# A hybrid decoder layer on eight cores: the second norm applied behind the next product, and a first load in steps

## The chip, the cores and the metric

One Trainium2 chip, one kernel on its eight cores. Each core holds a copy of all weights in HBM and works on its own tokens; nothing is sent between cores. The metric is device time in microseconds of the slowest core. The engines are TensorE (PE), VectorE (DVE), ScalarE (ACT), GpSimd (POOL) and SyncE (SP, which issues the transfers here).

## The reference

```python
def swiglu(x, wg, wu, wd):
    return (jax.nn.silu(x @ wg) * (x @ wu)) @ wd

def trunk_layer(x, attend, conv_prev, w_in_l, conv_w_l, w_out_l, wg_l, wu_l, wd_l, g_l, b_l):
    x = layer_norm(DN_ALPHA * x + 0.5 * swiglu(x, wg_l[0], wu_l[0], wd_l[0]), g_l[0], b_l[0])
    y, ks, vs, cs = token_mixer(x, attend, conv_prev, w_in_l, conv_w_l, w_out_l)
    x = layer_norm(DN_ALPHA * x + y, g_l[1], b_l[1])
    x = layer_norm(DN_ALPHA * x + 0.5 * swiglu(x, wg_l[1], wu_l[1], wd_l[1]), g_l[2], b_l[2])
```

All is float32. The model width is 1024 (8 tiles of 128), the hidden width 2816 (11 groups of 256). `layer_norm` is (x - mean) * rstd * g + b over the 1024 features of a token. The mixer joins windowed attention and a gated short convolution and ends in `w_out`.

## The kernel before

**Stages.** A core has 64 new prompt tokens and 4 sample tokens (68 in all), and 128 earlier ones that it needs for keys and values: 196 columns. The first feed-forward layer runs on all 196 (units `g`, `u` of group j, then the units `d`), the first norm follows, then the projections (`wi`), attention and convolution, `W_out` (four units, `wo`), the second norm, and the second feed-forward layer on 68 tokens (G, U, D of groups 0 to 10), then the last norm.

**Weights.** All weights are cut into 79 units of 1 MB, read in one order into a ring of eight raw buffers. A product has to be near float32, so each weight and each activation is split: ScalarE copies a raw half unit into a rounded high part (`weight_hi`, L846), VectorE subtracts to get the low part (`weight_lo`, L1138), both in rings of five units. In the second layer the weights stream past: `moving` (L520 to L522) makes three products, high by high, low by high, high by low, with the tokens as the stationary operand. In the first, the weights are stationary (`stationary`, L514 and L516: a pair of matmuls, 392 and 196 columns). Each engine runs a written-out list in program order, tied to the others by semaphores. SyncE loads unit n when unit n - 8 has been split. In the second layer's loop ScalarE and VectorE split unit m + 4 (`AHEAD`) in turn m, ahead of the turn's own work on rows: turn G0 splits D0 and then takes the Silu of group 0, turn U0 multiplies the hidden rows of group 0 (`h_rows`, L1468).

**The start.** Units 0 and 1 (g and u of group 0) come in quarters of 256 KB, in the order of their columns, and x in four transfers of two tiles each (`load_x`); `gate_up` (L524) takes the eight tiles of one column block, then the next, so that all of x is wanted within the first quarter of unit 0. Nine filler matmuls (`keep_busy`, L605) run ahead.

**The second norm.** The rows of `W_out` and of the residual (`residual_rows`, added through an identity matrix) gather in two banks, 68 tokens by 512 features each. VectorE takes their statistics (`row_statistics`, L1407), ScalarE the deviation, then both scale one half each into `z_rows` (L1427, L1086). TensorE fills the time with 11 fillers, transposes `z_rows` twice, once for each reader (`row_norm`, L738), and runs 2 more fillers. ScalarE scales and shifts each transposed tile by g and b into the high part `x2_hi` (L1093), VectorE does the same into `x2_t` (L1441) and subtracts to `x2_lo` (L1434). `gate_up_rows` takes G0 as the low parts come. The hidden rows go through the transposes at L800 (`hidden_transposes`), a high copy (L1105) and a low part (L1453) to the D unit; on TensorE the order is G0, U0, G1, hidden transposes of group 0, U1, D0, G2, and so on.

## Time and profile before

| | us |
|---|---|
| median of 3 runs (lowest, highest) | 327.08 (326.44, 327.12) |
| the profiled execution | 327.27 |
| its span on the slowest core (core 4) | 325.2 |
| spans of the eight cores | 323.5 to 325.2 |
| busy on the slowest core: TensorE, VectorE, ScalarE | 310.7, 255.5, 217.6 |

The span runs from the first to the last instruction of the core. A busy engine is one with an instruction under way; matmuls overlap, so the pace of TensorE is read from starts that follow one another, not from durations. "[0.28 <-DVE w_lo L1138]" at the end of a row is idle time ahead of it and what ended that. "x4" in a row joins four instructions of one line.

### The profile page before, as it was taken

Reading aid. Unit: us, or ns where it says so; the run is one execution under the profiler, and the core shown is the slowest. Engines: PE = TensorE matmul, PEld = TensorE weight load, DVE = VectorE, ACT = ScalarE, POOL = GpSimd, SP = SyncE. Lnnn points to the kernel's source line nnn. Section 1 sums busy time; section 2 is a strip of 40 time slices with the busy share of each in tenths; the row PEclk is TensorE's granted clock in tenths of the full one; section 3 lists DMA queues with packets and bytes.
Section 4 is the critical chain, followed back from the end, with each engine's and each line's share of the span. In section 5 each row is a group of like instructions: output and inputs, shape, how many; then the busy total and the mean of one; then the engine's idle time right before and its main releaser. Section 6 shows DMA issues by size and latency. Waiting matters only on the chain.

```text
span 325.2 us, 5382 instructions; the slowest of 8 cores (323.5 to 325.2 us)
## 1 busy us (share of the span) xinstructions
PE 310.7 (96%) x2161; PEld 287.8 (89%) x2161; DVE 255.5 (79%) x335; ACT 217.6 (67%) x331; POOL 8.1 (2%) x18
## 2 busy tenths in 40 slices
PE   6799999999999999999999999999999999999990
PEld 6799999999999999999999897679878898888860
DVE  2568988677778885876688899989999878888623
ACT  4558787556665684566477998949977767777420
POOL 0000000000002000010120000000000000000000
PEclk9599999999999999999999999999999999999996
DMA  7999999999517999999730969996999999996001
GB/s 165 325 328 340 343 302 315 345 345 311 168 64 233 318 341 340 315 333 386 236 106 9 321 209 321 313 321 203 328 331 342 346 335 336 334 350 220 30 0 34
DMA packets 16208, 86.47 MB, mean 266 GB/s; under 512 B 2596, under 2 KB 5100, under 8 KB 6260
## 3 DMA queue, kind: packets, MB, share of 16 engines
q1 hardware_dynamic: 16184, 86.14, 79.6%
q8 instruction: 17, 0.28, 0.4%
q14 instruction: 7, 0.06, 0.1%
HBM read 84.98 MB, written 1.15 MB: 265 GB/s over the span
## 4 chain that ended last, share of the span: by engine, by line
PE 83%; DVE 8%; ACT 3%; DMA 2%; issue 1%; SPq 1%; POOL 0%; DVEq 0%; ACTq 0%
PE banks L514 32%; PE banks L516 14%; PE banks L520 11%; PE banks L521 11%; PE banks L522 11%; DVE w_lo L1138 4%; ACT w_hi L846 2%; DMA x_res<-in_x_t 2%; PE banks L605 1%; DVE z_rows L1489 0%; DVE z_rows L1484 0%; PE banks L715 0%; PE banks L800 0%; PE banks L738 0%; PE banks L714 0%
## 5 line engine op out<-in xcount | busy, mean ns | idle before, releaser
L1138 DVE TENSOR_TENSOR w_lo<-w_raw,w_hi 128x1024 fp32r<-128x1024 f32 x154 | 183.9, 1227 | 26.6 <-ACT w_hi L846 25.4
L846 ACT ACTIVATE w_hi<-w_raw 128x1024 fp32r<-128x1024 f32 x154 | 155.9, 1051 | 31.2 <-PE banks L516 15.7
L514 PE MATMUL banks<-x_split,w_hi 128*128 128x392 f32 (+1 forms) x368 | 110.5, 371 | 3.1 <-DVE x_split L1194 2.1
L516 PE MATMUL banks<-x_split,w_lo 128*128 128x196 f32 (+1 forms) x368 | 94.0, 256 | 0.0
L514 PEld LDWEIGHTS banks<-x_split,w_hi 128*128 128x128 f32 x368 | 70.6, 192 | 4.5 <-DVE x_split L1194 2.6
L516 PEld LDWEIGHTS banks<-x_split,w_lo 128*128 128x128 f32 x368 | 71.8, 195 | 0.0
L520 PE MATMUL banks<-w_hi,x_hi 128*68 128x256 f32 (+1 forms) x240 | 67.9, 283 | 0.4 <-DVE x_lo L1292 0.4
L522 PE MATMUL banks<-w_hi,x_lo 128*68 128x256 f32 (+1 forms) x240 | 67.4, 281 | 0.0
L521 PE MATMUL banks<-w_lo,x_hi 128*68 128x256 f32 (+1 forms) x240 | 67.2, 280 | 0.0
L514 PE MATMUL banks<-h_hl,w_hi 128*128 128x392 f32 x176 | 51.4, 364 | 0.0
L516 PE MATMUL banks<-h_hl,w_lo 128*128 128x196 f32 x176 | 44.6, 253 | 0.0
L520 PEld LDWEIGHTS banks<-w_hi,x_hi 128*68 128x68 f32 (+1 forms) x240 | 33.3, 139 | 2.0 <-issue 0.8
L521 PEld LDWEIGHTS banks<-w_lo,x_hi 128*68 128x68 f32 (+1 forms) x240 | 33.3, 139 | 0.7
L516 PEld LDWEIGHTS banks<-h_hl,w_lo 128*128 128x128 f32 x176 | 33.7, 191 | 0.0
L522 PEld LDWEIGHTS banks<-w_hi,x_lo 128*68 128x68 f32 (+1 forms) x240 | 33.2, 138 | 0.0
L514 PEld LDWEIGHTS banks<-h_hl,w_hi 128*128 128x128 f32 x176 | 33.1, 188 | 0.0
L520 PE MATMUL banks<-w_hi,h_hi 128*68 128x512 f32 x44 | 17.4, 396 | 0.4 <-DVE h_lo L1453 0.4
L521 PE MATMUL banks<-w_lo,h_hi 128*68 128x512 f32 x44 | 17.4, 395 | 0.0
L522 PE MATMUL banks<-w_hi,h_lo 128*68 128x512 f32 x44 | 17.2, 392 | 0.0
L863 ACT ACTIVATE part_b<-banks 128x392 f32<-128x392 f32 x11 | 5.4, 492 | 13.1 <-PE banks L516 13.1
L853 ACT ACTIVATE part_b<-banks 128x392 f32<-128x392 f32 x11 | 5.4, 490 | 9.7 <-PE banks L516 9.7
L1148 DVE TENSOR_TENSOR banks<-banks,part_b 128x392 f32<-128x392 f32 x11 | 6.3, 571 | 6.7 <-ACT part_b L863 6.7
(183 smaller groups left out, 243.1 us busy)
## 6 DMA issues: line engine op xcount, KB each, us to landing
w_raw<-in_weights SPq DMA_DIRECT2D x77, 1024.0 KB, 14.3
w_raw<-in_weights SPq DMA_DIRECT2D x8, 256.0 KB, 7.9
x_res<-in_x_t SPq DMA_DIRECT2D x4, 196.0 KB, 5.3
norm_rows<-in_last_norm SPq DMA_DIRECT2D x1, 544.0 KB
bias_dram<-bias_row SPq DMA_DIRECT2D x1, 512.0 KB
bias<-bias_dram SPq DMA_DIRECT2D x4, 96.0 KB
out_y<-z_rows SPq DMA_DIRECT2D x2, 136.0 KB
out_u<-u_sb SPq DMA_DIRECT2D x1, 144.0 KB
```

Of the source, the lines that this page charges most:

```text
L514: nc.tensor.matmul(out[:, 0:2 * w], part(w_hi, n, at), both, start=start, stop=False)
L516: return nc.tensor.matmul(out[:, 0:w], part(w_lo, n, at), hi, start=False, stop=stop)
L520: nc.tensor.matmul(out, x_hi, part(w_hi, n, at, width), start=start, stop=False)
L521: nc.tensor.matmul(out, x_hi, part(w_lo, n, at, width), start=False, stop=False)
L522: return nc.tensor.matmul(out, x_lo, part(w_hi, n, at, width), start=False, stop=stop)
L605: nc.tensor.matmul(bank[:, b, 0:P], mean_of[:, :], mean_of[:, :], start=True, stop=True)
L846: nc.scalar.activation(w_hi[:, n % SLOTS, at], raw(n)[:, at], ACT.Copy).then_inc(hi_ready, 1)
L853: nc.scalar.activation(part_b[:, 0], bank[:, gate_banks(j), T1:2 * T1], ACT.Copy).then_inc(gate_b, 1)
L863: nc.scalar.activation(part_b[:, 1], bank[:, up_banks(j), T1:2 * T1], ACT.Copy).then_inc(up_b, 1)
L1138: nc.vector.tensor_tensor(w_lo[:, n % SLOTS, at], raw(n)[:, at], w_hi[:, n % SLOTS, at].bitcast(F32), ALU.subtract).then_inc(lo_dve, 1)
L1148: nc.vector.tensor_tensor(up, up, part_b[:, 1], ALU.add).then_inc(up_sum, 1)
```

## The change

**The norm behind the product.** For one token with raw row y, x2 @ W = rstd * (y*g) @ W - (mean*rstd) * (g @ W) + b @ W. So the raw rows, multiplied by g alone, are transposed and split as soon as a bank is complete, g and b are put beside them as columns 69 and 70 of the stationary operand, and G0 and U0 are multiplied by these 70 columns (`raw_half`, half of the features at a time). The 70 rows that come out are copied to SBUF, and a matmul in fp32 with a 70 by 68 matrix, diag(rstd) above -mean*rstd above ones (`norm_of`, transposed into `norm_t`), makes the 68 rows of the normed product (`fix`). The statistics, the scaling of `z_rows`, the transposes and x2 are still made, for G1 and what follows; x2's high part is now a copy of VectorE's result, and each tile is transposed once. `W_out`'s last two units are taken one bank at a time, so that the first bank is complete a half earlier. The fillers of the norm are gone. Gate and convolution of the second half move ahead of the splits of G0 and U0.

**The first units in steps.** Units 0 and 1 are laid out anew in DRAM: four half units of 512 KB, each with two tile rows of all four column blocks, g and u together. They come in turn with x's four pairs, the first half unit as two quarters, and unit 2 as two halves. `first_gate_up` runs four steps of eight tiles, with 1 and 2 fillers ahead of the first two.

The diff, cut to its core:

```diff
-FIRST_PIECES = (((0, KT // 2), (KT // 2, KT), (KT, KT + KT // 2), (KT + KT // 2, TILES)),
-                ((0, KT // 2), (KT // 2, KT), (KT, KT + KT // 2), (KT + KT // 2, TILES)))
-
-FIRST_QUARTERS = ((0, 0), (0, 1), (1, 0), (1, 1))
+FIRST_HALVES = 6
+STEPS = KT // 2
+FILLERS = (1, 2, 0, 0)
+STEP_TILES = [(n, i, k) for n in range(2) for i in range(2) for k in range(2)]
...
+        raw_split = x_split[:, 0:2 * KT * (OWN + 2)].rearrange("p (h k t) -> p h k t", h=2, k=KT)
+        raw_hi, raw_lo = raw_split[:, 0], raw_split[:, 1]
+        norm_of = sb("norm_of", [OWN, OWN + 2], F32)
+        norm_t = sb("norm_t", [OWN + 2, OWN], F32)
...
             load_x(0)
-            load_piece(0, 0)
-            load_x(1)
-            load_piece(0, 1)
-            load_x(2)
-            load_x(3)
-            load_piece(0, 2)
-            load_piece(0, 3)
-            for i in range(4):
-                load_piece(1, i)
-            for n in range(2, RAW + 1):
+            for q in range(2):
+                at = slice(q * HALF_UNIT // 2, (q + 1) * HALF_UNIT // 2)
+                src = bass.AP(tensor=weights.tensor, offset=q * HALF_UNIT // 2, ap=[[HALF_UNIT, P], [1, HALF_UNIT // 2]])
+                sp.dma_start(raw(0)[:, at], src).then_inc(halves_in[0] if q else quarter_in, 16)
+            for i in range(1, STEPS):
+                load_x(i)
+                load_half(i)
+            load_half(STEPS)
+            load_half(STEPS + 1)
...
+            def first_gate_up():
+
+                for step in range(STEPS):
+                    keep_busy(FILLERS[step], 7)
+                    pe.wait_ge(x_lo_done, step + 1)
+                    pe.wait_ge(first_lo, step + 1)
+                    for t, (n, i, k) in enumerate(STEP_TILES):
+                        if t == KT // 2:
+                            split_ready(step // 2, step % 2)
+                        k += 2 * step
+                        mm = stationary(bank[:, 2 * n + i, :], T1, step // 2, (step % 2 * KT + t) * P,
+                                        x_hl[:, k].rearrange("p h t -> p (h t)"), k == 0, k == KT - 1)
+                mm.then_inc(units_done, 2)
...
+            def raw_transposes(i):
+
+                pe.wait_ge(raw_rows_done, i + 1)
+                for c in range(4 * i, 4 * i + 4):
+                    tr = nc.tensor.transpose(bank[:, RAW_T[i], c % 4 * OWN:(c % 4 + 1) * OWN], z_rows[:, c * P:(c + 1) * P],
+                                             ident[0:OWN, 0:OWN])
+                tr.then_inc(raw_t_done, 1)
+
+            def raw_half(kind, i):
+                n = UNITS.index((kind, 0))
+                b = 0 if kind == "G" else 2
+                split_ready(n, i)
+                pe.wait_ge(raw_lo_done, i + 1)
+                for k in range(4 * i, 4 * i + 4):
+                    mm = moving(bank[0:OWN + 2, b, 0:2 * P], n, k * 2 * P, 2 * P, raw_hi[:, k, :], raw_lo[:, k, :], k == 0, k == KT - 1)
+                if i:
+                    mm.then_inc(units_done, 1)
+
             def row_norm():
 
+                pe.wait_ge(norm_of_done, 1)
+                nc.tensor.transpose(bank[0:OWN + 2, NORM_T, 0:OWN], norm_of[:, :], ident[0:OWN, 0:OWN]).then_inc(norm_t_done, 1)
                 for c in range(KT):
-                    if c % 2 == 0:
-                        pe.wait_ge((z_done, z_act)[c // 4], c % 4 // 2 + 1)
-
-                    for banks in (ZT_DVE, ZT_ACT):
-                        tr = nc.tensor.transpose(zt(banks, c), z_rows[:, c * P:(c + 1) * P], ident[0:OWN, 0:OWN])
-                    if c + 1 in ZT_FROM:
+                    if c % 4 == 0:
+                        pe.wait_ge((z_done, z_act)[c // 4], 1)
+                    tr = nc.tensor.transpose(zt(c), z_rows[:, c * P:(c + 1) * P], ident[0:OWN, 0:OWN])
+                    if c % 4 == 3:
                         tr.then_inc(zt_done, 1)
+
+            def fix(i):
+
+                pe.wait_ge(norm_copied, 1)
+                pe.wait_ge(sums_copied, i + 1)
+                nc.tensor.matmul(bank[0:OWN, 2 * i, 0:2 * P], norm_t[:, :], gate_rows[:, i, :], start=True, stop=True).then_inc(fixed, 1)
...
+            for u in range(2):
                 if u == 0:
                     pe.wait_ge(gated_lo, 1)
                 if u == 1:
                     gate_transposes(1)
                     pe.wait_ge(att_lo, 3)
+                split_ready(U_WO + u, 0)
+                split_ready(U_WO + u, 1)
+                for t in range(2):
+                    for half in range(2):
+                        mm = out_part(u, t, half)
                 mm.then_inc(units_done, 1)
-            keep_busy(11, ZT_DVE[2])
+
+            split_ready(U_WO + 2, 0)
+            split_ready(U_WO + 2, 1)
+            out_part(2, 0, 0)
+            out_part(2, 1, 0)
+            residual_rows(0, HALF_TILES[0])
+            pe.wait_ge(gated_lo, 2)
+            split_ready(U_WO + 3, 0)
+            split_ready(U_WO + 3, 1)
+            out_part(3, 0, 0)
+            out_part(3, 1, 0).then_inc(y_done, 1)
+            out_part(2, 0, 1)
+            out_part(2, 1, 1)
+            residual_rows(0, HALF_TILES[1])
+            raw_transposes(0)
+            out_part(3, 0, 1)
+            out_part(3, 1, 1).then_inc(units_done, 2)
+            raw_half("G", 0)
+            raw_transposes(1)
+            raw_half("U", 0)
+            raw_half("G", 1)
             row_norm()
-            keep_busy(2, Y_BANKS[0][1])
+            raw_half("U", 1)
+            fix(0)
+            fix(1)
...
             for j in range(GROUPS + 1):
-                if j < GROUPS:
+                if 0 < j < GROUPS:
                     gate_up_rows("G", j)
                 if 0 < j < GROUPS:
                     hidden_transposes(j - 1)
-                if j < GROUPS:
+                if 0 < j < GROUPS:
                     gate_up_rows("U", j)
...
+            for i in range(STEPS):
+                x_high(i)
+                act.wait_ge(halves_in[i] if i else quarter_in, 16)
+                quarter_hi(i, 0, first_hi)
+                if i == 0:
+                    act.wait_ge(halves_in[0], 16)
+                quarter_hi(i, 1, hi_ready)
+            for i in range(STEPS, FIRST_HALVES):
+                act.wait_ge(halves_in[i], 16)
+                weight_hi_half(i // 2, i % 2)
+            for n in range(FIRST_HALVES // 2, LEAD):
+                weight_hi(n)
...
             weight_hi(U_BG + 1 + AHEAD)
             weight_hi(U_WO + AHEAD)
+            gated_part(1)
             weight_hi(U_WO + 1 + AHEAD)
             nc.scalar.activation(warm[:, 0:1], eps[:, 0:1], ACT.Sqrt)
-            gated_part(1)
 
...
+            def raw_rows(i):
+                act.wait_ge(y_done, 1) if i == 0 else act.wait_ge(units_done, U_G2)
+                nc.scalar.activation(z_rows[:, i * HALF_D:(i + 1) * HALF_D], bank[0:OWN, Y_BANKS[0][i], :], ACT.Copy).then_inc(raw_rows_done, 1)
+
+            def raw_high(i):
+                act.wait_ge(raw_gained, i + 1)
+                nc.scalar.activation(raw_hi[:, HALF_TILES[i], 0:OWN], x2_t[:, HALF_TILES[i], :], ACT.Copy).then_inc(raw_hi_done, 1)
+
+            raw_rows(0)
+            weight_hi_half_in_turn(U_WO + 2 + AHEAD, 0)
+            raw_high(0)
+            raw_rows(1)
+            weight_hi_half_in_turn(U_WO + 2 + AHEAD, 1)
             row_deviation(0)
-
+            raw_high(1)
             act.wait_ge(row_shift_done, 1)
-            for i in range(2):
-                at = slice(i * 2 * P, (i + 1) * 2 * P)
-                nc.scalar.activation(z_rows[:, HALF_D + at.start:HALF_D + at.stop], bank[0:OWN, Y_BANKS[0][1], at], ACT.Identity,
-                                     bias=row_std[:, 2:3], scale=row_std[:, 1:2]).then_inc(z_act, 1)
-
-            for c in range(KT):
-                if c in ZT_FROM:
-                    act.wait_ge(zt_done, ZT_FROM.index(c) + 1)
-                w = KT + c
-                hi = nc.scalar.activation(x2_hi[:, c, :], zt(ZT_ACT, c), ACT.Identity, bias=coef[:, B0 + w:B0 + w + 1],
-                                          scale=coef[:, G0 + w:G0 + w + 1])
-                if c % 2:
-                    hi.then_inc(x2_hi_done, 1)
+            nc.scalar.activation(z_rows[:, HALF_D:D_MODEL], z_rows[:, HALF_D:D_MODEL], ACT.Identity,
+                                 bias=norm_of[:, OWN:OWN + 1], scale=row_std[:, 1:2]).then_inc(z_act, 1)
+            act.wait_ge(norm_t_done, 1)
+            nc.scalar.activation(norm_t[:, :], bank[0:OWN + 2, NORM_T, 0:OWN], ACT.Copy).then_inc(norm_copied, 1)
+
+            def raw_sums(i):
+
+                act.wait_ge(units_done, U_G2 + i + 1)
+                nc.scalar.activation(gate_rows[:, i, :], bank[0:OWN + 2, 2 * i, 0:2 * P], ACT.Copy).then_inc(sums_copied, 1)
+
+            raw_sums(0)
+            nc.scalar.activation(warm[:, 1:2], eps[:, 0:1], ACT.Silu)
+            for i in range(KT // 2):
+                if i == 2:
+                    raw_sums(1)
+                act.wait_ge(x2_dve, i + 1)
+                nc.scalar.activation(x2_hi[:, 2 * i:2 * i + 2, :], x2_t[:, 2 * i:2 * i + 2, :], ACT.Copy).then_inc(x2_hi_done, 1)
             weight_hi(U_G2 - 1 + AHEAD)
-            nc.scalar.activation(warm[:, 1:2], eps[:, 0:1], ACT.Silu)
...
+                    act.wait_ge(fixed, 1) if j == 0 else act.wait_ge(units_done, m + 1)
...
             weight_lo(U_BG + 1 + AHEAD)
-            weight_lo(U_WO + AHEAD)
-            weight_lo_half(U_WO + 1 + AHEAD, 0)
             convolve(1)
             gate(1)
-            weight_lo_half(U_WO + 1 + AHEAD, 1)
-            weight_lo_half(U_WO + 2 + AHEAD, 0)
-
-            def row_statistics(L, i, last_unit):
-
-                dve.wait_ge(y_done, L + 1) if i == 0 else dve.wait_ge(units_done, last_unit + 1)
-                nc.vector.bn_stats(row_stats[:, i, :], bank[0:OWN, Y_BANKS[L][i], :]).then_inc(stats_done, 1)
+            weight_lo(U_WO + AHEAD)
+            weight_lo(U_WO + 1 + AHEAD)
...
+            def raw_statistics(i):
+
+                dve.wait_ge(raw_rows_done, i + 1)
+                nc.vector.bn_stats(row_stats[:, i, :], z_rows[:, i * HALF_D:(i + 1) * HALF_D]).then_inc(stats_done, 1)
+
+            def raw_gain(i):
+                dve.wait_ge(raw_t_done, i + 1)
+                nc.vector.tensor_tensor(x2_t[:, HALF_TILES[i], :], raw_t(i),
+                                        per_tile(G0 + KT, OWN, HALF_TILES[i]), ALU.mult).then_inc(raw_gained, 1)
+
+            def raw_low(i):
+                dve.wait_ge(raw_gained, i + 1)
+                dve.wait_ge(raw_hi_done, i + 1)
+                nc.vector.tensor_tensor(raw_lo[:, HALF_TILES[i], 0:OWN], x2_t[:, HALF_TILES[i], :],
+                                        raw_hi[:, HALF_TILES[i], 0:OWN].bitcast(F32), ALU.subtract).then_inc(raw_lo_done, 1)
+
+            nc.vector.memset(norm_of[:, OWN + 1:OWN + 2], 1.0)
+            raw_statistics(0)
+            raw_gain(0)
+            raw_low(0)
+            weight_lo_half(U_WO + 2 + AHEAD, 0)
+            raw_statistics(1)
             row_mean(0)
+            raw_gain(1)
             row_inverse(0)
-
-            nc.vector.tensor_scalar(row_std[:, 2:3], row_mv[:, 0:1], row_std[:, 1:2], -1.0, ALU.mult, ALU.mult).then_inc(row_shift_done, 1)
-            for i in range(2):
-                at = slice(i * 2 * P, (i + 1) * 2 * P)
-                nc.vector.tensor_scalar(z_rows[:, at], bank[0:OWN, Y_BANKS[0][0], at], row_mv[:, 0:1], row_std[:, 1:2],
-                                        ALU.subtract, ALU.mult).then_inc(z_done, 1)
+            nc.vector.tensor_scalar(norm_of[:, OWN:OWN + 1], row_mv[:, 0:1], row_std[:, 1:2], -1.0, ALU.mult, ALU.mult
+                                    ).then_inc(row_shift_done, 1)
+            raw_low(1)
+            nc.vector.tensor_scalar(norm_of[:, 0:OWN], ident[0:OWN, 0:OWN], row_std[:, 1:2], None, ALU.mult).then_inc(norm_of_done, 1)
+            nc.vector.tensor_scalar(z_rows[:, 0:HALF_D], z_rows[:, 0:HALF_D], row_mv[:, 0:1], row_std[:, 1:2],
+                                    ALU.subtract, ALU.mult).then_inc(z_done, 1)
+            weight_lo_half(U_WO + 2 + AHEAD, 1)
...
+                    dve.wait_ge(fixed, 2) if j == 0 else dve.wait_ge(units_done, m + 1)
```

## Rows read from the trace of the kernel before

**Rows 1.** Windows: us, busy PE PEld DVE ACT POOL (count), clock, DMA, GB/s.

```profile
5.00:8.30 3.30, 1.85 (x10) 1.19 (x9) 1.81 (x3) 1.56 (x3) 0.00 (x0) 1.00 0.92 233
8.50:15.00 6.50, 5.04 (x19) 5.04 (x20) 3.35 (x6) 3.79 (x7) 0.00 (x0) 0.50 1.05 317
...
20.00:30.00 10.00, 9.96 (x69) 9.72 (x68) 8.52 (x10) 6.97 (x10) 0.00 (x0) 1.00 0.99 327
...
230.00:241.00 11.00, 10.61 (x80) 9.26 (x79) 11.00 (x13) 10.14 (x14) 0.00 (x0) 1.00 0.99 320
```

**Rows 2.** Waits view, TensorE, whole span: us in total, times, longest.

```profile
PE banks L514 <- DVE x_split L1194: 2.1, 2, 1.7
...
PE banks L520 <- DVE h_lo L1453: 0.4, 1, 0.4
```

**Rows 3.** Timeline of ScalarE, 0 to 22 us: start, duration, instruction, [idle before].

```profile
4.77 0.63 ACT L894 ACTIVATE w_hi<-w_raw 128x512 fp32r<-128x512 f32 x1 [0.55 <-DMA w_raw<-in_weights]
...
15.49 0.63 ACT L894 ACTIVATE w_hi<-w_raw 128x512 fp32r<-128x512 f32 x1
18.43 2.01 ACT L846 ACTIVATE w_hi<-w_raw 128x1024 fp32r<-128x1024 f32 x2 [2.31 <-DMA w_raw<-in_weights]
21.18 1.06 ACT L846 ACTIVATE w_hi<-w_raw 128x1024 fp32r<-128x1024 f32 x1 [0.73 <-DMA w_raw<-in_weights]
```

**Rows 4.** Timeline of TensorE, 0 to 22 us.

```profile
6.18 0.45 PE L514 MATMUL banks<-x_split,w_hi 128*128 128x392 f32 x1 [0.98 <-DVE w_lo L1199]
...
12.24 0.58 PE L514 MATMUL banks<-x_split,w_hi 128*128 128x392 f32 x1
...
12.78 0.58 PE L514 MATMUL banks<-x_split,w_hi 128*128 128x392 f32 x1
...
15.36 0.36 PE L514 MATMUL banks<-x_split,w_hi 128*128 128x392 f32 x1
...
15.65 0.36 PE L514 MATMUL banks<-x_split,w_hi 128*128 128x392 f32 x1
...
20.81 0.45 PE L514 MATMUL banks<-x_split,w_hi 128*128 128x392 f32 x1
```

**Rows 5.** Timeline of TensorE, 213 to 229 us (the second norm).

```profile
216.17 2.62 PE L605 MATMUL banks<-mean_of 128*128 128x128 f32 x22
218.62 1.37 PE L738 MATMUL banks<-ident,z_rows 68*128 68x68 f32 x16
219.83 0.66 PE L605 MATMUL banks<-mean_of 128*128 128x128 f32 x4
220.30 0.31 PE L520 MATMUL banks<-w_hi,x_hi 128*68 128x256 f32 x1
...
228.84 0.29 PE L800 MATMUL banks<-ident,h_rows 68*128 68x68 f32 x2
...
228.93 0.31 PE L520 MATMUL banks<-w_hi,x_hi 128*68 128x256 f32 x1
```

**Rows 6.** Timeline of VectorE, 218 to 229 us.

```profile
219.09 0.86 DVE L1441 TENSOR_SCALAR x_t<-banks,coef 128x68 f32<-128x68 f32 x3
...
222.18 3.49 DVE L1138 TENSOR_TENSOR w_lo<-w_raw,w_hi 128x1024 fp32r<-128x1024 f32 x3
...
228.25 0.41 DVE L1468 SCALAR_TENSOR_TENSOR h_rows<-banks,silu_rows 68x256 f32<-68x256 f32 x1
```

**Rows 7.** Timeline of ScalarE, 223 to 225 us.

```profile
223.50 1.28 ACT L1098 ACT_TABLE_LOAD   x1
224.79 0.20 ACT L1098 ACTIVATE warm<-eps 128x1 f32<-128x1 f32 x1
```

**Rows 8.** Timeline of TensorE, 200 to 202 us: the nearest matmul in fp32.

```profile
200.98 0.70 PE L715 MATMUL banks<-p_t,v_tok 64*128 64x256 f32 x2
201.60 0.70 PE L714 MATMUL banks<-p_t,v_tok 128*128 128x256 f32 x2
```

**Rows 9.** Timeline of ScalarE, 198.8 us: the nearest copy out of a bank.

```profile
198.83 0.57 ACT L1043 ACTIVATE p_t<-banks 128x512 f32<-128x512 f32 x1
```

More of the change, by code:

```diff
@@ L720, in attended, with residual_rows @@
                                  start=False, stop=True).then_inc(att_done, 1)
-            def residual_rows(L):
+            def residual_rows(L, tiles):
                 pe.wait_ge(ident_done, 1)
-                for c in range(KT):
+                for c in range(tiles.start, tiles.stop):
                     out = bank[0:OWN, Y_BANKS[L][c // 4], (c % 4) * P:(c % 4 + 1) * P]
@@ L757, in _, with out_part @@
             attended()
-            for u, tiles in enumerate(WO_UNITS):
-                n = U_WO + u
+            def out_part(u, t, half):
+                tile = WO_UNITS[u][t]
+                return moving(bank[0:OWN, Y_BANKS[0][half], :], U_WO + u, t * D_MODEL + half * HALF_D, HALF_D, mix_hi[:, tile, :],
+                              mix_lo[:, tile, :], u == 0 and t == 0, u == 3 and t == 1)
+            for u in range(2):
                 if u == 0:
@@ L789, in gate_up_rows @@
                         split_ready(n, k // 4)
[L790 removed]
+                    if j == 1 and kind == "G" and k % 2 == 0:
                         pe.wait_ge(x2_lo_done, k // 2 + 1)
@@ L1475, in _ @@
                     hidden_low(GROUPS - 1)
-            row_statistics(1, 0, LAST)
-            row_statistics(1, 1, LAST)
+            for i in range(2):
+                dve.wait_ge(y_done, 2) if i == 0 else dve.wait_ge(units_done, LAST + 1)
+                nc.vector.bn_stats(row_stats[:, i, :], bank[0:OWN, Y_BANKS[1][i], :]).then_inc(stats_done, 1)
             row_mean(1)
@@ L1568, in weight_stream @@
             unit = wide[kind][:, :, i].transpose(1, 0, 2)
-        unit = unit.reshape(P, TILES * P)
-        if n < len(FIRST_PIECES):
-            out[n] = np.concatenate([unit[:, t0 * P:t1 * P].reshape(-1) for t0, t1 in FIRST_PIECES[n]]).reshape(P, TILES * P)
-        else:
-            out[n] = unit
+        out[n] = unit.reshape(P, TILES * P)
+    pair = out[0:2].reshape(2, P, 2, STEPS, 2, P)
+    out[0:2] = pair.transpose(3, 1, 0, 2, 4, 5).reshape(2, 2, P, HALF_UNIT).transpose(0, 2, 1, 3).reshape(2, P, TILES * P)
+    halves = out[0:FIRST_HALVES // 2].reshape(FIRST_HALVES // 2, P, 2, HALF_UNIT)
+    out[0:FIRST_HALVES // 2] = halves.transpose(0, 2, 1, 3).reshape(FIRST_HALVES // 2, P, TILES * P)
     return out
```

149 lines of the change are left out of this document (62 added, 87 removed).

## The prediction, made before the change was run

> **What bounds the kernel now.** I read the windows view first, then TensorE's waits, then the timeline of each engine at the two places that the change touches. In the windows [rows 1] TensorE is busy nearly without a break from 20 us on, so time can be won only where it works on nothing useful, and there are two such places. The first is the start. TensorE's first real product stands at 6.18 and the third weight unit begins at 20.81 [rows 4]. The 64 matmuls of the first two units need 32 pairs at 0.29 us, 9.3 us, when the clock is full, so 5.3 of these 14.6 us are lost. The waits [rows 2] name 2.1 us for the split of x, and the clock takes the rest: between 8.5 and 15.0 us it was granted at half (1.2 GHz instead of 2.4) [rows 1], after stretches in which TensorE stood, and a pair then took 0.54 instead of 0.29 us [rows 4]. Behind the waits are the loads [rows 3]: ScalarE takes the first weight piece at 4.77, the last piece of unit 1 at 15.49, unit 2 at 18.43 and unit 3 at 21.18. The second place is the second norm: from 216.17 to 220.30 TensorE runs 26 filler rows and 16 transposes [rows 5], 4.1 us with no product of a weight in it.
>
> The reader should also see who is late just after that norm. TensorE runs on from 220.30 without a wait, but only just: VectorE delivers the hidden rows of group 0 at 228.25 + 0.41 = 228.66 [rows 6], and their transposes on TensorE start at 228.84, in turn [rows 5]. From 230 to 241 VectorE is busy 11.00 of 11.00 us [rows 1], and TensorE's only wait after the start is one of 0.4 us for it [rows 2]. So at this place VectorE is as near to the limit as TensorE.
>
> **The start.** The loads keep their bytes: x is 784 KB and the first two units are 2048 KB. The order changes: x tile pair by tile pair, each with the half unit of both matrices that belongs to it, in nine transfers instead of twelve, and unit 2 in two instead of one. SyncE issues two fewer; nothing else stands in its queue there. The products of gate and up run as four steps of 8 pairs, so a step needs 0.29 x 8 = 2.3 us of TensorE. The trace does not show transfers of 512 KB, so I bound their rate by the rows on either side. From 4.77 to 15.49 us 2380 KB came, 227 GB/s; between 20 and 30 us, with whole units, it is 327 GB/s [rows 1, 3]. At the slow rate the last half lands at 15.5 as now, its two quarters take 0.63 us each on ScalarE [rows 3] and about as much on VectorE, the last step begins at about 17, and with a half clock until 15 TensorE leaves the first two units at 20.0. At the fast rate the last half lands at 4.77 + 2380 KB / 327 GB/s = 12.2 us, the loads lead, and TensorE is the limit: 6.2, a wait of 0.8 ahead of step 1, 9.3 of work, and about 1.1 more for a stretch at half clock, 17.4. Against 20.8 that is a gain of 0.8 to 3.4 us. I take 2.0, near the middle, as 512 KB lies between 256 KB and 1 MB. The three fillers cost about 0.7 us inside waits that are longer. If the clock stays at half for longer than before, the gain falls to 0; that is the outer end. From unit 2 on TensorE has no gap [rows 1], and unit 3, which at its present 21.18 is split by 23.5, comes in time for a TensorE that reaches it near 23. So what is won here lasts.
>
> **The norm on TensorE.** Removed: 13 fillers and 8 duplicate transposes. Added: 8 transposes of the raw rows, one of the small matrix, and two corrections with 70 rows, in fp32. A transpose is 0.076 us (16 from 218.62 to 219.83 [rows 5]), a correction 0.62 (an fp32 matmul over 64 rows and 256 columns starts at 200.98, the next one at 201.60 [rows 8]). The four raw half products are the old first two units, 48 matmuls of 0.119 us (72 from 220.30 to 228.84 [rows 5]), 5.7 us. From 216.2: 17 transposes 1.3, products 5.7, corrections 1.25, some 0.3 of wait for the first split of the raw rows (copy 0.57 [rows 9], transposes 0.3, gain, high and low part some 0.4 each, with 2.8 us of W_out's last half products to hide them). G1 so starts at about 224.7, where before it stood 48 matmuls behind 220.30, at 226.0. TensorE alone gains 1.3 us.
>
> **The norm on VectorE and ScalarE.** Here the step fails, I think. The hidden rows of group 0 still stand behind the same work in VectorE's program order: eight scalings and four low parts of x2, then the splits of U1 and D0 (four halves), then the product. Added ahead of them are two gains, two low parts, a scaled identity and, on ScalarE, two copies of raw rows, two high parts, two copies of sums and one of the small matrix. Chain: x2 needs the transposes of the normed rows, which TensorE now runs after three of the raw halves: 216.2 + 0.3 (raw transposes) + 0.3 (wait) + 3 x 1.42 + 0.7 (transposes) = 221.7. The twelve x2 instructions took 3.1 us before (219.09 to 222.18 [rows 6]); now the high part is a ScalarE copy of what VectorE makes, and ScalarE first has the Silu table to load (1.28 + 0.2 [rows 7]), which I put at 0.6 more: 225.4. ScalarE turns to U1 only then, so VectorE waits 0.7 for its first half: 226.1. Four halves at 1.135 us (three from 222.18 in 3.4 [rows 6]) end at 230.7, the product at 231.1, and U1 on TensorE starts behind the hidden transposes at 231.3. Before, it began at 228.93, just behind 228.84 [rows 5]. That is 2.4 us **later**, although TensorE was ready 1.3 us earlier. TensorE finishes G1 at 224.7 + 2.85 = 227.5 and stands for 3.6 us. Bounds: if gains and low parts cost a third less and no ping-pong is lost, 1.0 later; if each is dearer by half, 3.2.
>
> **The clock after that stand.** No stand this long occurs after the start, so the trace shows its price only there: in 5.0 to 8.3 us TensorE was busy 1.85 of 3.30, and then the clock was half for 6.5 us and more [rows 1]. If the same follows 231, up to 6.5 us run at 0.54 for 0.29, and 6.5 x (1 - 0.29 / 0.54) = 3.0 us are lost; if it does not fall, or falls while TensorE stands, 0. I take 1.5, the middle, as part of the half-clock time will lie in the stand itself. The Trainium skill ("TensorE: Matmul & The Clock Gate", section on the HAM clock gate) says that "the default state is throttled, and activity releases the throttle"; by it the stand would bring the half clock with near certainty, and the sum would move toward the 3.0 end. The row at the start agrees with it; no row after the start tests it.
>
> **The smaller parts.** The gains and biases of the raw split are four instructions of 128 x 8 in the projection stage, beside weights that are split ahead; if that cover were gone they cost some 0.3 us once. Gate and convolution of the second half move ahead of two weight units on VectorE: nine small instructions, by estimate 1.5 us of delay for the splits of G0 and U0, which TensorE wants from 216 and 218 on; in return it no longer waits for that gate ahead of its fourth W_out unit (up to 0.3 us, about what the first four raw transposes cost). The loads into those two buffers go out as much later, for units that are eight units, over 20 us, away. The corrections' copies are counted in the chain.
>
> **Sum.** -2.0 (start) + 2.4 (stand) + 1.5 (clock) = +1.9 us. The profiled execution took 327.27 us (span 325.2 and 2.1 around it), 0.2 above the median 327.08, so 329.2 on its own scale and 329.0 on that of the runs.
>
> **Rivals.** (a) *Loads lead and the clock holds*: start -3.4, stand +2.4, clock 0: -1.0, 326.1 us. For it: 327 GB/s is shown with large transfers, and fillers stand in the early gaps. Against: the first 15 us moved less with the engines as busy, and a gap after 227 is far longer than those at the start. It decides at a start gain above 2.4 with no half clock after 231. (b) *VectorE keeps pace*: the product for group 0 is not late, TensorE's own 1.3 comes through, no stand: -3.3, 323.8. For it: the old chain had ScalarE and VectorE waiting for each other too. Against: VectorE's 11.00 of 11.00, and every added instruction lies ahead of that product. (c) *The start gives nothing*: bytes land as before and the low clock stays: 0 + 2.4 + 1.5 = +3.9, 331.0. (d) *The change does not do what it says*: the raw products start no earlier than the normed ones did and the loads are no faster; 327.1.
>
> **How the numbers follow.** Forecast 0.50 (its own range 327.6 to 330.6), (a) 0.17, (b) 0.10, (c) 0.18, (d) 0.05. A difference under 0.2%, 0.65 us, is what a measurement of this kernel can't tell from none. Faster: most of (a) 0.11 and (b) 0.10. Same: the rest of (a) 0.06, (d) 0.05, an edge of the forecast 0.03. Slower: 0.47 and (c) 0.18. The range leaves out (b) and what lies beyond the dear bounds: 325.2 to 332.0.
>
> **What would show it.** Start: the third unit's first matmul at 18 to 20 us. Norm: G1's first matmul near 222.7 (224.7 less the start's gain); then, in TensorE's waits, one of 3 to 4 us of the hidden transposes for VectorE's hidden rows; behind it a stretch of half clock. No such wait, or a third unit before 17.5, would make the forecast wrong.

## The result, and the profile after

The changed kernel takes 329.8 us, against 327.1: a ratio of 1.0088, interval 1.0070 to 1.0106. It is **slower by 0.9%**, 2.9 us by the ratio (2.3 to 3.5). In many executions some cores were granted a lower clock over long stretches, whatever the kernel; two of the changed kernel's six (338.1 and 338.8 us) are left out above for it, rows of such cores are not used, and where a whole time carries it (338 to 343 us in some runs below) single stretches of the other cores are compared. The median of all six is 330.6, the number from which the expectations of experiments 2 to 4 count; the profile is that of the 338.8.

The spans of the four cores of that profile that can be compared (the eight of before: 323.5 to 325.2 us), with the mean granted clock:

```profile
core 0: 327.8 us, clock 0.985
core 1: 325.7 us, clock 0.980
...
core 4: 326.7 us, clock 0.984
core 5: 326.3 us, clock 0.985
```

Core 4 first, the core of all rows ahead of the prediction. TensorE's waits (us in total, times, longest):

```profile
PE banks L871 <- DVE h_rows L1565: 3.6, 1, 3.6
PE banks L531 <- DVE w_lo L1291: 2.3, 2, 1.6
...
PE banks L791 <- ACT gate_rows L1181: 0.5, 1, 0.5
```

The reader is to see that the waits of the start, 2.1 us for the split of x [rows 2] and 1.0 for that of weights (L514, `w_lo` L1199), became 2.3 for the split of weights, and that a new wait of 3.6 us stands on top: TensorE stands idle for it, and below it is called the stand. TensorE's timeline shows where:

```profile
9.38 0.70 PE L531 MATMUL banks<-x_split,w_hi 128*128 128x392 f32 x1 [1.56 <-DVE w_lo L1291]
...
19.49 0.37 PE L531 MATMUL banks<-x_split,w_hi 128*128 128x392 f32 x1
...
202.17 0.45 PE L537 MATMUL banks<-w_hi,mix_hi 128*68 128x512 f32 x1
...
215.18 0.31 PE L537 MATMUL banks<-w_hi,x_split 128*70 128x256 f32 x1 [0.30 <-DVE x_split L1507]
...
223.19 0.62 PE L791 MATMUL banks<-gate_rows,norm_t 70*68 70x256 f32 x2 [0.53 <-ACT gate_rows L1181]
223.46 0.47 PE L537 MATMUL banks<-w_hi,x_hi 128*68 128x256 f32 x1
...
226.34 0.28 PE L539 MATMUL banks<-w_hi,x_lo 128*68 128x256 f32 x1
230.24 0.34 PE L871 MATMUL banks<-ident,h_rows 68*128 68x68 f32 x2 [3.62 <-DVE h_rows L1565]
```

The third unit begins at 19.49 (20.81 before [rows 4]), W_out at 202.17 (203.53 before), the raw products at 215.18 (the normed ones before at 220.30 [rows 5]). The second correction stands behind a wait of 0.53 for the copy of its sums; its two records last 0.62 us, but G1 follows at 223.46, 0.27 behind its start, where the prediction took 0.62 from start to start [rows 8]. G1's last product starts at 226.34; then TensorE stands for 3.62 us. What it waits for, in VectorE's timeline:

```profile
220.61 1.38 DVE L1538 TENSOR_SCALAR x_t<-banks,coef 128x68 f32<-128x68 f32 x5 [0.35 <-PE banks L783]
222.61 0.30 DVE L1531 TENSOR_TENSOR x_lo<-x_t,x_hi 128x136 fp32r<-128x136 f32 x1 [0.62 <-ACT x_hi L1189]
...
224.28 0.30 DVE L1531 TENSOR_TENSOR x_lo<-x_t,x_hi 128x136 fp32r<-128x136 f32 x1 [0.18 <-ACT x_hi L1189]
225.22 4.63 DVE L1230 TENSOR_TENSOR w_lo<-w_raw,w_hi 128x1024 fp32r<-128x1024 f32 x4 [0.65 <-ACT w_hi L923]
229.77 0.41 DVE L1565 SCALAR_TENSOR_TENSOR h_rows<-banks,silu_rows 68x256 f32<-68x256 f32 x1
```

The scaling of x2 starts at 220.61 (219.09 before [rows 6]) although W_out began 1.36 earlier; VectorE then has four gaps, 0.35 + 0.62 + 0.18 + 0.65 = 1.80 us, where it waits for TensorE's transposes and for ScalarE's high parts; the splits end at 229.8, and the hidden rows follow. The clock (the column ahead of the DMA share), in the windows of core 4 and of core 0:

```profile
9.00:12.50 3.50, 3.12 (x13) 3.12 (x13) 2.57 (x5) 1.77 (x4) 0.00 (x0) 0.51 1.00 307
226.00:230.00 4.00, 0.62 (x6) 0.37 (x4) 4.00 (x5) 4.00 (x6) 0.00 (x0) 1.00 0.18 35
230.00:234.00 4.00, 3.76 (x21) 3.76 (x22) 4.00 (x6) 3.58 (x7) 0.00 (x0) 0.61 1.01 367
```

```profile
229.00:236.00 7.00, 5.33 (x26) 5.33 (x27) 7.00 (x9) 5.95 (x8) 0.00 (x0) 0.52 0.96 307
```

At the start core 4 is at half clock for 3.5 us (for 6.5 before [rows 1]). Behind the stand it is at half for most of 230 to 234 (mean 0.61), core 0 for all of 229 to 236 (0.52). VectorE is busy 4.00 of 4.00 in both of core 4's later windows.

For the comparison of all runs I read four places in each trace: the third unit's first product, W_out's first product, and from there to the hidden transposes of groups 0 and 2 and to TensorE's last product. From the third unit to W_out nearly every core takes 182.7 us (within 0.2; a load that came late made it 184 on one core of the fourth start run and one of the second run of experiment 5), and from W_out on cores of one kernel agree within some 0.1 us as long as the clock is full, so differences of 0.2 us can be read here that a whole time does not show. A dash stands where no core can be compared.

```
kernel                         third unit:   from W_out's first product to
                               mean, latest  transposes 0   2      last product
before                         20.4  20.8    25.32   43.04         112.4
after                          19.0  19.9    28.07   46.7 - 47.8   115.8 - 116.8
1, start alone (fourth run)    19.5  21.5    25.33   43.04         112.4
2, norm alone                  20.1  20.4    28.07   -             -
3, stand filled                18.8  19.6    28.07   45.87         114.9
4, rows first                  19.4  19.9    25.80   45.86         114.9
5, split early (second run)    19.2  19.8    24.66   44.73         113.7 - 113.9
```

### The profile page after: what moved, and what is told of

It is laid out like the page before. It is cut to its first block, busy times and chain, and to the rows that moved or that the text cites. A ratio compares the mean times of both kernels' runs of the same rounds, so it can differ in the third digit from the quotient of the medians.

```text
span 336.8 us, 5372 instructions; the slowest of 8 cores (325.7 to 336.8 us)
## 1 busy us (share of the span) xinstructions
PE 319.0 (95%) x2146; PEld 294.7 (88%) x2146; DVE 256.9 (76%) x342; ACT 218.5 (65%) x335; POOL 8.3 (2%) x18
## 4 chain that ended last, share of the span: by engine, by line
PE 83%; DVE 9%; ACT 3%; DMA 2%; issue 1%; SPq 1%; POOL 0%; DVEq 0%; ACTq 0%
PE banks L531 30%; PE banks L533 14%; PE banks L537 12%; PE banks L538 12%; PE banks L539 12%; DVE w_lo L1230 4%; DMA w_raw<-in_weights 2%; ACT w_hi L923 1%; PE banks L871 1%; DVE z_rows L1587 0%; DVE z_rows L1582 0%; ACT L1184 0%; PE banks L742 0%; PE banks L741 0%; PE banks L712 0%
## 5 line engine op out<-in xcount | busy, mean ns | idle before, releaser
L531 PE MATMUL banks<-x_split,w_hi 128*128 128x392 f32 (+1 forms) x368 | 109.3, 368 | 2.6 <-DVE w_lo L1291 2.6
L539 PE MATMUL banks<-w_hi,x_lo 128*68 128x256 f32 (+1 forms) x224 | 66.3, 296 | 0.0
L537 PEld LDWEIGHTS banks<-w_hi,x_hi 128*68 128x68 f32 (+1 forms) x224 | 34.2, 153 | 1.8 <-issue 0.8
L538 PEld LDWEIGHTS banks<-w_lo,x_hi 128*68 128x68 f32 (+1 forms) x224 | 34.2, 153 | 0.9
L539 PEld LDWEIGHTS banks<-w_hi,x_lo 128*68 128x68 f32 (+1 forms) x224 | 34.2, 153 | 0.0
L537 PE MATMUL banks<-w_hi,h_hi 128*68 128x512 f32 x44 | 18.9, 430 | 0.0
L539 PE MATMUL banks<-w_hi,h_lo 128*68 128x512 f32 x44 | 18.9, 430 | 0.0
L538 PE MATMUL banks<-w_lo,h_hi 128*68 128x512 f32 x44 | 18.9, 429 | 0.0
L1210 ACT ACTIVATE silu_rows<-banks 68x256 f32<-68x256 f32 x11 | 4.2, 378 | 14.0 <-PE banks L539 14.0
```

Source lines behind the costliest of these rows:

```text
L531: nc.tensor.matmul(out[:, 0:2 * w], part(w_hi, n, at), both, start=start, stop=False)
L537: nc.tensor.matmul(out, x_hi, part(w_hi, n, at, width), start=start, stop=False)
L538: nc.tensor.matmul(out, x_hi, part(w_lo, n, at, width), start=False, stop=False)
L539: return nc.tensor.matmul(out, x_lo, part(w_hi, n, at, width), start=False, stop=stop)
L1210: nc.scalar.activation(silu_rows[:, j % 2, :], bank[0:OWN, j % 2, 0:2 * P], ACT.Silu).then_inc(silu2_done, 1)
```

## The experiments

**1. The new start alone** (run four times). The loads, the splits and the four steps of the changed kernel in the kernel before; the norm stays as it was:

```diff
-            for i in range(4):
-                load_piece(1, i)
...
+            for i in range(1, STEPS):
+                load_x(i)
+                load_half(i)
...
+                if j == 0:
+                    first_gate_up()
+                    continue
```

> The kernel before with the new start alone (first load as two, first two units as one in four steps; the norm as before). Theory: the start saves about what the changed kernel's core 4 shows at the third unit (20.81 to 18.62), so the time is 327.1 - 2.0 = 325.1 us, between 324.5 and 326.0, and TensorE reaches the second norm some 2 us earlier on the slowest core. Rival: the earlier start is given back before the norm, because a split or a load is late there: 327.1.

The 18.62 in it is misread by six products: that core's third unit starts at 19.49. Measured: 338.4 us beside 340.0 on the same chip. On cores 4 to 7 the mean span over its runs is 324.0 against 325.0 of the kernel before, half of what was expected.

> The kernel of the first experiment (the new start alone) once more, on another chip. Theory: on the undisturbed cores of the first run the hidden transposes of group 0 stand at 226.1 to 227.4 against 227.9 to 228.8 in the kernel before, 1.4 us earlier, with nothing given back: 327.1 - 1.5 = 325.6 us, between 324.8 and 326.3. Rival: a core whose loads come late sets the time, as only the slowest counts: 326.8 or more, no change.

Measured: 340.7 beside 341.0, ratio 1.0001, interval 0.9969 to 1.0034: too wide to tell the theory from the rival.

> The new start alone a third time, for a comparison in which no core's clock is held down for long. By the traces so far the stretch from the third unit to W_out takes 182.7 us and that from W_out to the last product 112.4 us, the same as before, so only the slowest core's third unit counts: 19.9 us against 20.8. Theory: 327.1 - 0.9 = 326.2 us, between 325.4 and 326.6. Rival 1: the mean over the cores counts (19.0 against 20.4), 325.7 or less. Rival 2: no difference.

Measured: 339.1 beside 339.9; cores 4 to 7 again 324.0 against 325.1. In its profile one core began the third unit only at 21.68.

> The new start alone, for its total: W_out's first product on the slowest core stood at 202.6 in the changed kernel's profile and at 203.5 in that of the kernel before, and from there to the end the two take 112.4 us alike. Theory: 0.9 us less than before, 0.3%, between 0.1% and 0.6% less. Rival 1: a core whose loads are late (third unit at 21.7 us, as one had in the third run) sets the time, no difference or slower. Rival 2: the mean of the cores counts, 0.4% or more.

Measured: 326.5 us beside 327.2, ratio 0.9983, interval 0.9967 to 0.9999. The mean span over the cores fell by 1.1 us (324.1 to 323.0), that of the slowest core by 0.6 (325.1 to 324.5). The theory holds, and what rival 1 names is there too and keeps the gain small: in this profile core 6 begins the third unit at 21.46, core 5 at 18.48. Core 6, TensorE's timeline and its window behind it:

```profile
11.46 0.67 PE L514 MATMUL banks<-x_split,w_hi 128*128 128x392 f32 x1 [2.54 <-DVE w_lo L1206]
```

```profile
11.00:18.00 7.00, 6.54 (x25) 6.57 (x25) 5.23 (x9) 4.88 (x9) 0.00 (x0) 0.51 1.03 350
```

Core 5, the same window:

```profile
11.00:18.00 7.00, 6.78 (x47) 6.81 (x47) 5.02 (x9) 4.72 (x8) 0.00 (x0) 1.00 1.01 337
```

One wait of 2.54 us ahead of step 2, and core 6 gets half the clock for the next 7 us, 25 matmuls to core 5's 47. Which core that is changes from run to run, and the slowest core sets the time.

**2. The new norm alone.** The other half of the change, on the old start:

```diff
+            raw_half("G", 0)
+            raw_transposes(1)
+            raw_half("U", 0)
+            raw_half("G", 1)
             row_norm()
-            keep_busy(2, Y_BANKS[0][1])
+            raw_half("U", 1)
+            fix(0)
+            fix(1)
```

> The kernel before with the new norm alone (raw products, 70-row corrections, the moved gate and splits; the start as before). Theory: the whole loss and more is here, 330.6 + 2.0 = 332.6 us, between 331.0 and 333.5, with one stand of TensorE of about 3.6 us for the hidden rows of group 0 and half clock behind it. Rival 1: the norm costs little by itself and the stand appears only because TensorE comes earlier: 327 to 328 and a stand under 2 us. Rival 2: VectorE keeps pace, 325.8.

Measured: 342.4 us beside 340.0; cores 4 to 7 have a mean span of 328.8 against 325.0, the slowest of them 330.0 against 326.1: 3.7 to 3.9 more, the lower edge of the theory's 3.9 to 6.4. Core 1's waits, and the same window on core 1 and on core 4:

```profile
PE banks L861 <- DVE h_rows L1571: 3.6, 1, 3.6
```

```profile
229.00:236.00 7.00, 5.00 (x35) 4.23 (x36) 7.00 (x9) 6.58 (x10) 0.00 (x0) 1.00 0.93 298
```

```profile
229.00:236.00 7.00, 5.25 (x26) 5.25 (x27) 7.00 (x9) 6.04 (x8) 0.00 (x0) 0.51 1.02 318
```

The stand is there without the earlier start: 3.6 us on all eight cores, so both rivals fall. The whole loss is in the norm: the changed kernel's 2.9 us and the 0.6 to 1.0 that the start gained add up to 3.5 to 3.9. The clock fell to half at the stand on six cores, core 4 among them, and not on cores 1 and 2.

**3. The stand filled.** 14 products of no use ahead of the hidden transposes of group 0, nothing else:

```diff
+                if j == 1:
+                    keep_busy(14, 6)
                 if 0 < j < GROUPS:
                     hidden_transposes(j - 1)
```

> The changed kernel with 14 filler products on TensorE ahead of the hidden transposes of group 0, 14 x 0.22 = 3.1 us at full clock, inside the stand of 3.6. The stand stays, only the clock behind it is held. Theory: half clock after the stand (3.4 to 6.8 us of it by core) costs 1.5 to 3 us: 328.4 us, between 327.5 and 329.3, and no half clock between 226 and 237. Rival: after the stand VectorE sets the pace, so TensorE's clock costs nothing there: 330.6, with the half clock gone.

Measured: 340.3 us beside 340.0 in all; by stretches on cores 4 to 7:

```profile
226.07 3.29 PE L629 MATMUL banks<-mean_of 128*128 128x128 f32 x28
229.85 0.34 PE L871 MATMUL banks<-ident,h_rows 68*128 68x68 f32 x2 [0.49 <-DVE h_rows L1567]
```

```profile
229.00:236.00 7.00, 6.50 (x46) 5.18 (x45) 7.00 (x9) 6.58 (x9) 0.00 (x0) 1.00 0.97 329
```

The transposes start 28.07 behind W_out as without the fillers, the clock is 1.00, and the last product comes 114.88 behind W_out, not 115.8 to 116.8. So the half clock costs 0.9 us on core 4 and 1.7 to 2.0 on cores 0, 1 and 5, the rival (nothing) falls, and 2.5 us are lost with a full clock. The changed kernel was not run beside this one, so the 2.2 us expected in whole times are not shown; the stretches give 0.9 to 2.0 by core.

**4. The rows first.** ScalarE's silu and VectorE's hidden rows of group 0 ahead of the split of the first down unit:

```diff
-                weight_hi(m + AHEAD)
+                if (kind, j) != ("G", 0):
+                    weight_hi(m + AHEAD)
...
+                if (kind, j) == ("G", 0):
+                    weight_hi(m + AHEAD)
...
-                if not late_weights:
+                if not late_weights and (kind, j) != ("G", 0):
                     weight_lo(m + AHEAD)
...
                 if late_weights:
+                    weight_lo(m - 1 + AHEAD)
                     weight_lo(m + AHEAD)
```

> The changed kernel with the hidden rows of group 0 (and ScalarE's silu for them) ahead of the split of the first down unit instead of behind it. Theory: the stand of 3.6 us shrinks to about 1.5, but VectorE's work up to the second down unit is the same, so TensorE waits again for the splits that are late next (about 1.7 and 1.0 us); only the clock can gain: 329.0 us, between 327.8 and 330.0. Rival: the place of the hidden rows in the order is the whole loss; with 2.1 us less stand the time falls by 2 and the clock's share comes on top: 327 or less. Second rival: nothing, 330.6.

Measured: 339.1 us beside 340.0 in all; by stretches on core 4, its waits and a window:

```profile
PE banks L537 <- DVE h_lo L1553: 2.6, 2, 1.7
PE banks L871 <- DVE h_rows L1568: 1.4, 1, 1.4
```

```profile
224.00:246.00 22.00, 18.03 (x130) 15.10 (x129) 22.00 (x24) 19.19 (x24) 0.00 (x0) 1.00 0.81 276
```

The transposes of group 0 come 2.27 us earlier (25.80 behind W_out, not 28.07), but those of group 2 stand at 45.86 where they were at 45.87 in experiment 3, and the end is the same 114.9. The stand is only split up: 1.4 for the rows, 1.7 and 0.9 for the hidden low parts that stand behind the splits. VectorE is busy 22.00 of 22.00 us. Its queue is the bound, and the place of the rows in it is not; the rival falls. The clock stays full, as in experiment 3, so only the clock's share is gained, as the theory said.

**5. Half a split moved ahead as well** (run twice). On top of experiment 4, ScalarE's and VectorE's split of U1's first half go into the gaps of the norm:

```diff
+            weight_hi_half_in_turn(U_G2 - 1 + AHEAD, 0)
             act.wait_ge(norm_t_done, 1)
...
             weight_lo_half(U_WO + 2 + AHEAD, 1)
+            weight_lo_half(U_G2 - 1 + AHEAD, 0)
...
-            weight_lo(U_G2 - 1 + AHEAD)
+            weight_lo_half(U_G2 - 1 + AHEAD, 1)
```

> The kernel with the rows of group 0 first, and besides the split of the first half of U1 moved into the gaps that ScalarE and VectorE have in the norm (ScalarE's part ahead of the copy of the small matrix, VectorE's ahead of the eight scalings). Theory: what costs is that the splits of U1, D0 and G2 begin 3 us later behind the norm than before (225.2 against 222.2); one half of them (1.1 us) taken out of that queue gives 1.0 us against the kernel with the rows first alone, that is 327.4 us, between 326.6 and 328.2. Rival: VectorE's queue isn't the bound and the time is that of the kernel with the rows first, 328.4 or more.

Measured: 340.7 us beside 341.0, ratio 0.9979, interval 0.9948 to 1.0010: between 0.5% less and 0.1% more than the kernel before, where 0.1% more was expected; too wide to tell.

> The new start and the new norm with the hidden rows of group 0 and half a split moved ahead, for its total. By the traces so far, from W_out's first product to the end: 112.4 us in the kernel before, 114.9 with the rows first, 1.1 less than that here, 113.8; with 0.9 from the start on the slowest core that is 0.5 us more than before, 327.6, between 327.0 and 328.2, and 2.5 to 3 us less than the changed kernel. Rival: the clock falls in one of the shorter waits too, 329 or more.

Measured on the chip of the fourth start run: ratio 0.9982, interval 0.9965 to 0.9999, that is 326.6 us beside 327.2. On cores 2 to 5 W_out to the last product takes 113.7 to 113.9, as expected, 1.1 less than with the rows first alone. Core 2, VectorE's timeline:

```profile
217.88 0.54 DVE L1527 TENSOR_SCALAR z_rows<-z_rows,row_mv,row_std 68x512 f32<-68x512 f32 x1
218.34 2.35 DVE L1234 TENSOR_TENSOR w_lo<-w_raw,w_hi 128x1024 fp32r<-128x1024 f32 x2
220.60 1.37 DVE L1543 TENSOR_SCALAR x_t<-banks,coef 128x68 f32<-128x68 f32 x5
221.89 0.30 DVE L1536 TENSOR_TENSOR x_lo<-x_t,x_hi 128x136 fp32r<-128x136 f32 x1
```

Two halves stand ahead of the scalings where one did, and the gaps of 0.35 and 0.62 are gone. The whole is 1 us better than expected; the stretch from W_out to the last product is not. Most of that us can be found outside it, as far as one profile of each goes. In these runs the time is 1.8 us above the span of the slowest core, in every run of the kernel before on this chip 2.05 to 2.18. And behind the start of the last product core 4 of the kernel before, its slowest, took 9.24 us (the other seven 8.5 to 8.6), where cores 2 to 5 here take 8.4 to 8.7; in none of the profiles with the new norm does a core take more than 8.8. Why these two are shorter no run shows.

**6. The changed kernel again**, as control of the runs beside it.

> The changed kernel unaltered, as the control for the runs beside it. All theories: 330 us, 0.9% above the kernel before, with the stand of 3.6 us and 3.4 or 6.8 us at half clock behind it.

Measured: 342.8 us beside 341.0, 0.5% more; the transposes come 28.06 to 28.08 behind W_out on all eight cores, as in the first profile.

**7. The first load as one.** The new start alone with one transfer for the first half unit:

```diff
-            for q in range(2):
-                ...
-                sp.dma_start(raw(0)[:, at], src).then_inc(halves_in[0] if q else quarter_in, 16)
+            load_half(0)
...
-                act.wait_ge(halves_in[i] if i else quarter_in, 16)
+                act.wait_ge(halves_in[i], 16)
```

> The new start alone, with the first half unit loaded by one transfer of 512 KB instead of two of 256 KB. Theory: ScalarE's first weight part waits for the whole half, some 1.0 to 1.5 us longer, and TensorE's first product moves from 6.0 to about 7.2; step 2 waits for its own loads anyway, so most of it is hidden: 0.3 to 0.8 us above the new start with two transfers. Rival: one transfer fewer brings the rest earlier by as much, no difference.

Measured: 340.6 us beside 341.0 (ratio 0.9972, 0.9925 to 1.0020), where the start alone had 1.0001: no difference that can be told. TensorE's first product stands at 6.2 to 9.6 us by core instead of 5.6 to 6.7, the third unit at 17.8 to 21.9 (mean 19.7) instead of 18.4 to 20.9 (mean 19.1). The first product is later, as the theory said, and on the third unit the difference of the means, 0.5, is less than the spread of the cores.

**8. More fillers at the start.** The new start alone:

```diff
-FILLERS = (1, 2, 0, 0)
+FILLERS = (1, 8, 4, 0)
```

> The new start alone with fillers (1, 8, 4, 0) instead of (1, 2, 0, 0) ahead of its four steps, so that TensorE stands less while it waits for the loads (the waits ahead of steps 2 and 3 are 1 to 2.7 us). Theory A: the loads set when the third unit begins, the cores that are late there are late with a full clock too: no half clock before 16 us on any core, and the slowest third unit stays at 19.5 to 20 us; the time is that of the new start, within 0.3 us. Theory B: the half clock sets it: all cores start the third unit by 18.8 us, 1 us less. Rival: the fillers themselves delay a step where nothing is waited for: 0.5 us more.

Measured: 339.8 us beside 339.9, where the start alone took 339.1 on the same chip. The third unit stands at 18.2 to 21.8; the latest is no earlier. Cores 0 and 4 fell to half clock at 9 us all the same, and there the fillers ran mostly at half too; core 0:

```profile
11.41 2.67 PE L612 MATMUL banks<-mean_of 128*128 128x128 f32 x16
13.83 0.43 PE L514 MATMUL banks<-x_split,w_hi 128*128 128x392 f32 x1
```

These eight fillers took 2.4 us and the step waited for them, though VectorE's splits for it had ended at 12.58. The wait that came ahead of the half clock (2.03 us on core 0, up to 9.27, for the second quarter) lies within the first step, where no fillers stand, so the run did not hold the clock there and theory B is not tested on these cores. The rival holds on those two cores. Theory A fails in its first part, as the half clock was not gone, and its latest third unit is 21.8 where 19.5 to 20 was expected; but core 7 kept the full clock and began that unit at 20.55, so a core can be late by its loads.

## Why the prediction was right, and where its terms were off

**The forecast itself.** Slower was right, and 329.8 lies in the range of 325.2 to 332.0. The sum was +1.9, measured +2.9: 1.0 too little.

**The start, -2.0: mis-sized.** Core 4's W_out begins 1.36 us earlier, the mean of the eight cores 1.3, the latest core 0.9 (203.53 to 202.61). The new start alone gives 0.6 us in whole times. Two things were wrong in the step. It bounded the loads by the size of a transfer, and its slow bound, 227 GB/s, counts x and the first two units alone while later units came at the same time. In all, core 4 was loaded at 290 GB/s before and at 285 in the changed kernel, with the DMA share at 1.01 and 0.99 (the mean of the eight cores is 295 and 292 GB/s), so the new transfers were not faster; windows of core 4, before and after:

```profile
5.00:15.00 10.00, 6.89 (x29) 6.23 (x29) 5.30 (x9) 5.36 (x10) 0.00 (x0) 0.67 1.01 290
5.00:15.00 10.00, 7.73 (x41) 7.22 (x41) 5.41 (x9) 5.25 (x10) 0.00 (x0) 0.83 0.99 285
```

And it took the gain from one core's rows; a gain counts on the core that is last, and the loads come at different times by core. ScalarE's split of the second quarter starts at 5.8 us on core 1 of the changed kernel and at 7.97 on core 4, and the last half of the first two units is split from 14.62 on core 4, where the last quarter was split from 15.49 before [rows 3]: 0.9 earlier, not the 3.3 of the fast bound. The forecast's mark, a third unit at 18 to 20 us, was met on the core read (19.49) and on six of the other seven cores.

**The stand, +2.4: right.** The transposes stand 2.75 us later behind W_out, on every core, and with the clock held the end is 2.5 later. The wait is 3.62 where 3.6 was worked out, G1 starts at 223.46 where 222.7 was given (0.64 of it the smaller gain of the start). The gaps of the norm were put at 0.6 + 0.7; measured 0.62 + 0.18 + 0.65 for ScalarE and 0.35 for TensorE. One part of its reasoning was too narrow: the hidden rows were late because of their place "behind the same work". Experiment 4 puts them ahead of half of it and the end does not move; what counts is that VectorE's split of U1 starts 3.3 us later against W_out (225.22 - 202.17 = 23.05; before, as the second of three halves from 222.18, 19.8), as experiments 4 and 5 show.

**The clock, +1.5: right in kind, a little low.** Half clock came in or just behind the stand on all eight cores of the changed kernel's profile. Against the filled stand it cost 0.9 us on core 4 and 1.7 to 2.0 on cores 0, 1 and 5; the slowest core pays the larger sum. The Trainium skill ("TensorE: Matmul & The Clock Gate", section on the HAM clock gate) was quoted with "the default state is throttled, and activity releases the throttle", by which the half clock was near certain. The trace agrees for the changed kernel (0.52 over 229 to 236 us on core 0), and not in experiment 2: there cores 1 and 2 stood for the same 3.6 us and kept 1.00. The measurement decides: behind one and the same stand the clock fell for 7 us, for half of that, or not at all.

**The sum by what was measured,** core 0 of the changed kernel against core 4 of the kernel before, the slowest that can be compared: -0.9 (start) + 2.5 (VectorE's queue) + 1.7 (clock) = +3.3 up to the last product. Behind the start of that product core 0 takes 8.65 us, core 4 took 9.24, 0.6 less, and the time around the span is 1.8 to 2.0 us where it was 2.1; that leaves +2.4 to +2.6, beside 2.9. These last two are in no term of the prediction, and that they made up for part of the start is luck. Core 0 (327.8) has the latest third unit and the long half clock at once.

**The rivals.** (a) needed a start gain above 2.4 on the slowest core and no half clock: neither came. (b), VectorE keeps pace, falls by the 3.62. (c), 331.0 with nothing from the start, is hardly farther from 329.8 than the forecast's 329.0; its condition was half met, as the slowest core kept 0.9 of the start, but the low clock did not stay there as long as before (3.5 us on core 4 for 6.5). (d) falls: the raw products begin at 215.18 on core 4 and the normed ones did at 220.30 [rows 5].

**What TensorE won in the norm** (1.3 us by the prediction) went into the stand: G1 ends earlier and waits longer.

## What to carry to other kernels

Work taken off one engine's path can be worth nothing where the next stage's queue on another engine starts later by it: write down when that queue's first and last instruction run, before and after, and look for gaps in it that can take a piece of its work (half a split moved there gave 1.1 us, an order of the same work gave 0). A stand also costs what its clock fall costs, on the core that is hit hardest, so fill it, as experiment 3 did, or move work until it is several shorter waits, as experiments 4 and 5 did. Count a gain on the slowest core of several profiled executions, not on one core of one.

The two versions that beat both kernels are the new start with the old norm (0.9983) and experiment 5 (0.9982), each by 0.6 us with an interval that ends just short of no change; the new norm as it was made beats neither. As the start alone gives as much as experiment 5, no run shows a gain by the new norm.

## What the runs showed of the hardware

- The same program and the same stand of 3.6 us on TensorE led to a full clock, some 3.5 us at half or some 7 us at half, by core; waits of 1.4, 1.7 and 0.9 us in a row (experiment 4) led to no fall on cores 4 to 7, and a wait of 2.54 us at the start to 7 us at half.
- The second transfer of 256 KB, issued 0.5 us behind the first on every core, was split from 5.1 to 8.3 us by core; the earlier start spreads the third unit over 17.6 to 21.7 us, where the old one gave 19.8 to 20.8.
- Fillers behind a fall of the clock did not bring it back at once: on core 0 in experiment 8 they ran mostly at half and held up the step behind them (2.4 us for eight, where 14 took 3.3 at full clock).
